# Last mixer: own rows turned behind the third feature tile, own tiles paced among the features, row chains inside the value tiles

## What was changed

The stream's order becomes: features 0 to 3, two `mix_q` tiles, feature 4, two `mix_q`, feature 5, two `mix_fq`, feature 6, two `mix_fq`, feature 7, four `mix_og`, eight value tiles. The own rows are transposed behind the third feature tile, and the gate projection goes ahead of the fifth. The value tiles compute rows for the 256 tokens only; the 16 meta rows are computed by plain fp32 matmuls in four strips (`meta_strips`). The scores, gates and head sums of the own rows are issued between the value tiles (`own_rows`). One output tile and thirteen peer-query tiles now lie outside the ring: three new buffers are loaded once the own rows are picked, seven when the value tiles are done. Further dummy matmuls (`keep_busy`) stand behind the value tiles and around the output tiles. VectorE's and ScalarE's orders follow.

```diff
+AHEAD_FREE, AHEAD_PICKED, AHEAD_SPLIT = 4, 3, 7
+IN_AT = (0, 1, 2, 3, 6, 9, 12, 15) + tuple(range(20, 28))
+OWN_AT = {"mix_q": (4, 5, 7, 8), "mix_fq": (10, 11, 13, 14), "mix_og": (16, 17, 18, 19)}
...
-    add("mix_o", 8)
-    add("peer_q", 2 * KC - AHEAD)
+    add("mix_o", 7)
+    add("peer_q", 2 * KC - AHEAD + 1)
...
             for j in range(8):
+                if j == 4:
...
                 split_columns("mix_in", j, bank, mix_x_hi, mix_x_lo, L2, ...)
...
+                if j == 2:
+                    pe.wait_ge(own_ok, 2)
+                    for c in range(KC):
+                        last = nc.tensor.transpose(ps[:, 2, c * OWNC:(c + 1) * OWNC], xsn[0:OWNC, c * P:(c + 1) * P], ident[0:OWNC, 0:OWNC])
+                    last.then_inc(own_done, 1)
+                for k in (0, 1) if j in (3, 4) else ():
+                    own_queries(2 * (j - 3) + k)
+                for k in (0, 1) if j in (5, 6) else ():
+                    own_fox_queries(2 * (j - 5) + k)
...
+            pe.wait_ge(qrow_ok, 1)                 # transposes of the queries
...
+            own_gate(0)
+            own_gate(1)
+            pe.wait_ge(qrow_ok, 2)
+            nc.tensor.transpose(ps[:, 4, 0:P], fqrow, ident).then_inc(qt_done, 1)
+            pe.wait_ge(fm_free, fmc["pe"])
+            pe.wait_ge(fsq_ok, 1)
+            feature_sums(0)
+            own_gate(2)
+            own_gate(3)
+            pe.wait_ge(fvar_ok, 1)
+            feature_sums(2)
...
+            def meta_strips(w, k, start, stop):
+                for s in range(HPC):
+                    last = nc.tensor.matmul(ps[s * OWN:s * OWN + META, 6, 0:D // HPC], meta_T[:, k, :], w[:, quarter(s)],
+                                            start=start, stop=stop, tile_position=(0, s * OWN))
...
+            def own_rows(k):
+                if k == 0:                          # head rows, forget rows of the own tokens
...
+                if k == 1:                          # decay row; sums of the queries
...
+                if k == 2:                          # mLSTM scores
...
+                if k == 3:                          # forget columns
...
+                if k == 4:                          # attention scores
...
+                if k == 5:                          # turn of the mLSTM weights
...
+                if k == 6:                          # turns of the attention weights
...
-            pe_split_rows(pe, "mix_in", 8, lambda part, k, t: (mix_x_hi, mix_x_lo)[part][:, k, S0[t][0]:S0[t][0] + S0[t][1]],
-                          VB, between)
+            pe_split_rows(pe, "mix_in", 8, lambda part, k, t: (mix_x_hi, mix_x_lo)[part][:, k, S0[t + 1][0]:S0[t + 1][0] + P],
+                          VB, own_rows, strips=lambda k, w_hi, w_lo: (meta_near(k, w_hi, w_lo), meta_far(k)))
+            keep_busy(6, 3)
...
+            split_lo(dve, "mix_in", 8)
+            split_lo(dve, "mix_in", 9)
...
+            split_lo(dve, "mix_in", 10)
...
+            split_lo(dve, "mix_in", 11)
...
+            split_lo(dve, "mix_in", 12)
...
+            split_lo(dve, "mix_in", 13)
...
+            split_lo(dve, "mix_in", 14)
...
+            split_lo(dve, "mix_in", 15)
```

More of the change, by code:

```diff
@@ L332, in build @@
         ahead = [arena[:, at:at + D] for at in (mix_at - 2 * D, mix_at - D, NKEY * SEQ - 6 * D, cand_at)]
+        ahead += [x[:, 0, :], x[:, 1, :], arena[:, NKEY * SEQ - 4 * D:NKEY * SEQ - 3 * D]]
         ahead += [arena[:, mix_at + i * D:mix_at + (i + 1) * D] for i in range(4)]
@@ L504, in build @@
         FM += [("tile", plan["nsa_raw"][0] + j) for j in range(16)]
-        FM += [("tile", plan["mix_k"][0] + j) for j in range(8)] + [("small", 1 + GH)]
+        FM += [("tile", plan["mix_k"][0] + IN_AT[j]) for j in range(4)] + [("small", 1 + GH)]
+        FM += [("tile", plan["mix_k"][0] + IN_AT[j]) for j in range(4, 8)]
         def fm_wait(eng, k):
@@ L557, in at, with own_at @@
             late_ = name == "nsa_in" and tile >= 16
+            if name == "mix_in":
+                return plan["mix_k"][0] + IN_AT[tile]
             return plan[name][0] + tile + (plan["cmp"][1] if late_ else 0)
+        def own_at(name, k):
+            return plan["mix_k"][0] + OWN_AT[name][k]
         def split_hi(act, name, tile):
@@ L585, in split_columns @@
         def split_columns(name, tile, bank, x_hi, x_lo, width=SEQ, first=None):
-            n = plan[name][0] + tile
+            n = at(name, tile)
             w_hi, w_lo = v3(W_HI[name][tile % HI], P), v3(ring_lo[:, n % RING, :], P)
@@ L615, in split_hidden, with pe_split_rows @@
             nc.vector.tensor_tensor(hT_lo[:, buf, :], full, hT_hi[:, buf, :].bitcast(F32), ALU.subtract).then_inc(done, 1)
-        def pe_split_rows(pe, name, first, lhs, banks, between=None, ready=None):
+        def pe_split_rows(pe, name, first, lhs, banks, between=None, ready=None, strips=None):
             for k in range(KC):
-                n = plan[name][0] + first + k
+                n = at(name, first + k)
                 w_hi, w_lo = W_HI[name][(first + k) % HI], ring_lo[:, n % RING, :]
@@ L624, in pe_split_rows @@
                 split_wait(pe, name, first + k)
+                if strips:
+                    strips(k, w_hi, w_lo)
                 for t, pair in enumerate(banks):
@@ L1103, in _, with own_queries @@
             keep_busy(1, 5)
-            for j in range(8):
+            def own_queries(k):
+                if k == 0:
+                    pe.wait_ge(own_ok, 3)
+                n = own_at("mix_q", k)
+                w_wait(pe, n)
+                w = v3(ring[:, n % RING, :], 512)
+                for c in range(2):
+                    for h in range(2):
+                        last = nc.tensor.matmul(q_half(3, h), xo[:, 2 * k + c, :], w[:, c, quarter(h)],
+                                                start=(k == 0 and c == 0), stop=(k == 3 and c == 1), tile_position=(0, 2 * OWN * h))
+                last.then_inc(tile_done, 1)
@@ new lines, in own_fox_queries @@
+            def own_fox_queries(k):
+                n = own_at("mix_fq", k)
+                w_wait(pe, n)
+                w = v3(ring[:, n % RING, :], 512)
+                for c in range(2):
+                    for b in range(HPC):
+                        last = nc.tensor.matmul(strip(4, b, P), xo[:, 2 * k + c, CONVP:OWNC], w[:, c, b * P:(b + 1) * P],
+                                                start=(k == 0 and c == 0), stop=(k == 3 and c == 1), tile_position=(0, b * OWN))
+                last.then_inc(tile_done, 1)
@@ new lines, in own_gate @@
+            def own_gate(k):
+                n = own_at("mix_og", k)
+                w_wait(pe, n)
+                w = v3(ring[:, n % RING, :], 512)
+                for c in range(2):
+                    for h in range(MH):
+                        last = nc.tensor.matmul(ps[h * OWN:(h + 1) * OWN, 5, 0:MD], xo[:, 2 * k + c, CONVP:OWNC], w[:, c, h * MD:(h + 1) * MD],
+                                                start=(k == 0 and c == 0), stop=(k == 3 and c == 1),
+                                                tile_position=(0, h * OWN))
+                last.then_inc(tile_done, 1)
@@ new lines, in _ @@
+            for j in range(8):
+                if j == 4:
+                    bank = fm_begin(pe)
+                    wg2h, wg2l = v3(wg2_hi, 36), v3(wg2_lo, 36)
+                    pe.wait_ge(pool_ok, WG2_OK)
+                    for c in range(KC):
+                        for i, (w, a) in enumerate(((wg2h, mix_x_hi), (wg2l, mix_x_hi), (wg2h, mix_x_lo))):
+                            last = nc.tensor.matmul(ps[0:36, bank, 0:L2], w[:, c, :], a[:, c, :],
+                                                    start=(c == 0 and i == 0), stop=(c == KC - 1 and i == 2))
+                    last.then_inc(small_done, 1)
@@ L1115, in _ @@
                     last.then_inc(own_done, 1)
[L1117 to L1127, removed]
@@ L1128, in _ @@
-            last.then_inc(small_done, 1)
+                if j == 2:
+                    pe.wait_ge(own_ok, 2)
+                    for c in range(KC):
+                        last = nc.tensor.transpose(ps[:, 2, c * OWNC:(c + 1) * OWNC], xsn[0:OWNC, c * P:(c + 1) * P], ident[0:OWNC, 0:OWNC])
[4 more added lines that the diff above has]
+                    own_fox_queries(2 * (j - 5) + k)
@@ L1129, in _, with feature_sums @@
             S0 = [(0, META), (META, P), (META + P, P)]
-            VB = [(6, 7), (2, 3), (4, 5)]
+            VB = [(2, 3), (4, 5)]
             linv = v3(lin, L2)
             headsf = v3(con("heads_f"), P)
[L1134 to L1145, removed]
+            def feature_sums(j0):
+                for j in range(2):
+                    last = nc.tensor.matmul(ps[:, j, 0:L2], con("ones64"), fsall[:, (j0 + j) * L2:(j0 + j + 1) * L2], start=True, stop=True)
+                last.then_inc(fss_done, 1)
@@ new lines, in _ @@
+            pe.wait_ge(qrow_ok, 1)
+            for h in range(2):
```

(176 more changed lines are left out.)

157 lines of the change are left out of this document (61 added, 96 removed).

## What the kernel has to compute

```python
h_res = concat([meta, x])                       # 16 + 256 rows
hn = rmsnorm(h_res, norm_mix)
mq, mk, mv, mo, mi, mf, fq, fk, fv, ff = split(hn @ w_in)
mq, mk = split(silu(causal_dwconv(concat([mq, mk]), conv_qk)))      # 4 taps
y_m = mlstm(mq, mk, mv, mo, mi, mf)             # 4 heads of 128, gated by sigmoid(mo)
y_f = forgetting_attention(fq, fk, fv, ff)      # 8 heads of 64, q and k normed
h_res = h_res + concat([y_m, y_f]) @ w_out
h_res = h_res[:, 16:]
h_res = h_res + peer(rmsnorm(h_res, norm_ffn), w_query, ...)        # top-k experts
```

## Where the time went without the edit

| what | value |
|---|---|
| time, median of 3 runs | 1020.95 us (1020.32 to 1021.82) |
| profiled execution, its own time | 1022.05 us |
| its span on the slowest core (core 1) | 1020.2 us |
| spans of the 8 cores | 1010.3 to 1020.2 us |
| TensorE busy | 848.0 us, 83% |
| VectorE busy | 688.0 us, 67% |
| ScalarE busy | 466.5 us, 46% |
| chain that ended last | TensorE 65%, VectorE 17%, issue 7%, ScalarE 6%, DMA 3% |
| stream tiles into the ring | 241 of 512 KB, median 4.2 us from issue to landing |

### Its profile

One profiled execution on the slowest core, in us unless ns is written; L12 is line 12 of the kernel. 1 busy time (PEld: TensorE's weight loads), 2 busy tenths in 40 slices (PEclk: granted clock), 3 DMA queues, 4 the chain that ended last, 5 costly groups with the idle time before them and its releaser, 6 DMA issues.

```text
span 1020.2 us, 14070 instructions; the slowest of 8 cores (1010.3 to 1020.2 us)
## 1 busy us (share of the span) xinstructions
PE 848.0 (83%) x5544; PEld 704.4 (69%) x5544; DVE 688.0 (67%) x1191; ACT 466.5 (46%) x820; POOL 112.2 (11%) x119
## 2 busy tenths in 40 slices
PE   5999999999999989889999999999999996610000
PEld 5877578999999889657668899999978763200000
DVE  4585457777777888765335777777778554187588
ACT  4464355555555657775545655555564534010000
POOL 1000000000000027200000000000000001047770
PEclk9999999999999999999899999999999996665555
DMA  9455034666666536272005665666653439549994
GB/s 281 121 184 171 15 106 133 181 187 186 188 186 186 177 86 185 82 207 62 1 1 174 194 188 185 186 190 182 187 195 109 126 100 317 211 144 339 334 336 170
DMA packets 48194, 173.22 MB, mean 170 GB/s; under 512 B 5520, under 2 KB 6672, under 8 KB 47744
## 3 DMA queue, kind: packets, MB, share of 16 engines
q1 hardware_dynamic: 36528, 129.85, 42.2%
q0 software_dynamic: 10800, 39.33, 11.5%
q10 hardware_dynamic: 800, 3.14, 1.0%
HBM read 171.12 MB, written 0.13 MB: 168 GB/s over the span
## 4 chain that ended last, share of the span: by engine, by line
PE 65%; DVE 17%; issue 7%; ACT 6%; DMA 3%; another core or an unknown queue 1%; SPq 0%; ACTq 0%; DVEq 0%
PE ps L605 11%; PE ps L592 10%; PE ps L593 10%; PE ps L594 10%; PE ps L629 9%; DVE ring_lo L572 3%; DMA ring<-stream 3%; DVE xn L2265 2%; DVE x L2279 2%; PE ps L1058 1%; PE ps L1287 1%; PE ps L922 1%; PE ps L1032 1%; PE ps L858 1%
## 5 line engine op out<-in xcount | busy, mean ns | idle before, releaser
L592 PE MATMUL ps<-ffn_x_hi,ffn_hi 128*128 128x256 f32 x704 | 198.4, 282 | 2.3 <-DVE ffn_x_lo L471 2.3
L593 PE MATMUL ps<-ffn_x_lo,ffn_hi 128*128 128x256 f32 x704 | 198.5, 282 | 0.0
L594 PE MATMUL ps<-ffn_x_hi,ring_lo 128*128 128x256 f32 x704 | 198.3, 282 | 0.0
L572 DVE TENSOR_TENSOR ring_lo<-ring,ffn_hi 128x1024 fp32r<-128x1024 f32 x132 | 157.5, 1221 | 0.0
L565 ACT ACTIVATE ffn_hi<-ring 128x1024 fp32r<-128x1024 f32 x132 | 138.6, 1053 | 38.8 <-PE ps L605 38.8
L592 PEld LDWEIGHTS ps<-ffn_x_hi,ffn_hi 128*128 128x128 f32 x704 | 133.2, 189 | 4.8 <-issue 3.0
L593 PEld LDWEIGHTS ps<-ffn_x_lo,ffn_hi 128*128 128x128 f32 x704 | 132.7, 188 | 1.8
L594 PEld LDWEIGHTS ps<-ffn_x_hi,ring_lo 128*128 128x128 f32 x704 | 133.1, 189 | 0.0
L1342 ACT ACTIVATE arena<-ps,prm 128x256 f32<-128x256 f32 x88 | 49.7, 565 | 137.0 <-PE ps L594 136.8
L572 DVE TENSOR_TENSOR ring_lo<-ring,early_hi 128x1024 fp32r<-128x1024 f32 x53 | 69.1, 1310 | 45.3 <-ACT early_hi L565 45.0
L1316 PE MATMUL ps<-x,cst 128*32 128x256 f32 x16 | 1.9, 634 | 115.8 <-DVE x L2279 115.8
(11 more groups left out here) (539 smaller groups left out, 1925.2 us busy)
## 6 DMA issues: line engine op xcount, KB each, us to landing
ring<-stream SPq DMA_DIRECT2D x241, 512.0 KB, 4.2
arena<-stream POOLq DMA_DIRECT2D x8, 512.0 KB, 7.7
prm<-params SPq DMA_DIRECT2D x1, 1124.0 KB, 12.6
cst<-consts SPq DMA_DIRECT2D x1, 1033.0 KB, 15.8
x<-x_in ACTq DMA_DIRECT2D x2, 512.0 KB, 5.3
arena<-keys ACTq DMA_DIRECT2D x1, 1024.0 KB, 8.6
early<-stream POOLq DMA_DIRECT2D x2, 512.0 KB, 16.6
arena<-arena SPq DMA_DIRECT2D x4, 128.0 KB, 4.1
```

The costliest lines, as they stand in the source:

```text
L572: nc.vector.tensor_tensor(ring_lo[:, n % RING, :], ring[:, n % RING, :], W_HI[name][tile % HI].bitcast(F32), ALU.subtract).then_inc(lo_ok, 1)
L592: nc.tensor.matmul(ps[:, bank, 0:width], w_hi[:, c, :], x_hi[:, c, :], start=(c == 0), stop=False)
L593: nc.tensor.matmul(ps[:, bank, 0:width], w_hi[:, c, :], x_lo[:, c, :], start=False, stop=False)
L594: last = nc.tensor.matmul(ps[:, bank, 0:width], w_lo[:, c, :], x_hi[:, c, :], start=False, stop=(c == KC - 1))
```

## On the chip

The kernel now needs 0.94% less time.

| | before | after |
|---|---|---|
| time, median | 1021.54 us (8 runs) | 1013.16 us (8 runs) |
| ratio, 95% interval | | 0.9906 (0.9886 to 0.9927) |
| profiled span, slowest core | 1020.2 us (core 1) | 1009.4 us (core 0) |
| spans of the 8 cores | 1010.3 to 1020.2 us | 996.9 to 1009.4 us |

The ratio is 9.6 us of 1021.54; 11.5 were forecast, and the time lies in the range.

The account below looks back on a forecast made before the run. TensorE was taken to wait more than compute, on streamed tiles and row work behind the value tiles. Gains of 37.5 us less costs of 26 gave net 11.5: 1009.5 us, 1000 to 1018 us 8 times in 10.

Parts of the forecast that it names:

- The own tiles' loads: Behind the value tiles, TensorE's wait for the streamed own tiles falls away as they load among the features: 9.7 us gained.
- The row chains: Alternating row work between the first wait's end and the number matmuls hides in the value tiles: 9.6 us gained, 4 paid.
- The long reciprocal ahead of a split: VectorE now has the 6.95 us reciprocal ahead of the split of a value tile: 5 us of cost.
- The third row set: Value tiles drop one of three row sets: 11.2 us gained; the meta strips, 44 matmuls at about 0.07 us, cost 3.
- The output tiles: Resident output tiles end most of the 7.90 us wait at the last one: 5 us gained.
- Six us of waits for the stream: Fifteen more 512 KB tiles, 23 us of transfers, in a stretch whose matmuls grow by about 8: 6 us of cost.
- 8 us of new transposes, copies and head sums: Between features and values, this new work alternates between engines: 8 us of cost.
- The peer queries: Of the 9.72 us of peer queries, a better clock may return 2 us.

## Review

### Why the prediction was right, and which of its steps missed

The direction and the size were right: the forecast was 11.5 us, the runs gave 9.6 us (ratio 0.9906, 0.9886 to 0.9927), and 10.7 us in the stretch from the picking of the own rows to the last peer query (119.4 to 108.6 us, mean of the cores).

**The main cause is the move of the own tiles to among the features, with the buffers and dummies that go with it, and it gains behind the number matmuls** (the first product of the heads, weights times values). With the meta rows put back as a third row set and five of the seven row groups put back behind the value tiles, so that the move, its buffers and the dummies are all that is left, the kernel keeps 6.3 of the 10.7 us, and 5.9 of the 9.6 us of time (1017.1 us, ratio 0.9942). The stretch from the value tiles to the number matmuls falls from 23.1 to 10.5 us, but the one ahead of the values grows by 15.8, so up to the number matmuls the move by itself costs 3.1 us. From there to the last peer query 31.6 us became 22.2: TensorE no longer waits for the last output tile (4.1 us in the mean before), and most output matmuls take 379 ns instead of 634. The loads alone don't do this: with the own tiles not loaded in the kernel before, that stretch fell by only 1.8 us. The other two parts, the row chains among the value tiles and the strips, bring 8.9 us up to the number matmuls and lose 4.5 of them behind. The dummies are no part of it on balance: without them the stretch to the last peer query was 0.6 us shorter, less than the scatter.

Step by step:

- *The own tiles' loads, 9.7 us.* Oversized. With just these loads left out of the kernel before, the stretch fell by 5.5 us and the time by 4.6 (ratio 0.9955), and only 3.7 of it came ahead of the number matmuls. The 9.73 us in the chain of waits was the length of transfers in whose shadow row work and small matmuls ran; TensorE was idle for the own tiles 3.5 us on the slowest core.
- *The row chains, 9.6 us less 4 for their matmuls among the value tiles.* Right in size: with five row groups behind the tiles the way from the picking to the number matmuls was 5.1 us longer. The whole was longer by only 1.1 us, because the peer queries then no longer waited.
- *The long reciprocal ahead of a split, 5 us.* Oversized: it took 6.95 us, but on the slowest core TensorE waited 0.8 us for the split behind it, and 4.5 us for all splits around the value tiles.
- *The third row set, 11.2 us less 3 for the strips.* Oversized: with the meta rows back the value tiles took 3.5 us more and the whole 2.1. The strips were undersized. The forecast priced them by an output tile whose eight records took 1.12 us, as if these were eight matmuls; but the program has four for such a tile, as each of these fp32 matmuls stands twice in the trace (32 peer-query matmuls are 64 records). The 44 strip matmuls took some 5.4 us, 1.42 in each of three value tiles and 0.56 in each of two. Waits for VectorE's splits took another part: 4.5 us with strips, 3.2 with the third row set.
- *The output tiles, 5 us.* About right in sum: the stretch from them to the peer queries fell from 16.4 to 9.9 us. Again the 7.90 us in the chain was not idle time: TensorE waited 3.7 us there on the slowest core (4.1 in the mean), and the rest came from the clock.
- *Six us of waits for the stream and 8 us of new transposes, copies and head sums ahead of the values.* Oversized: the stretch grew by 16.0 us, but some 8 of them are the own tiles' matmuls that moved there (8.2 us busy on core 0). TensorE waited 1.0 us for the stream on the slowest core, at the first value tile.
- *The peer queries, 2 us from a better clock.* **This step failed, with the wrong sign**: they went from 8.9 to 11.3 us. Seven late loads start when the value tiles end, and the three peer tiles in the ring come beside them. Before, these loads started 30.5 us ahead of the peer queries on the slowest core; now it is 16.7, so TensorE arrives before the ring's tiles land, waits (3.6 us on the slowest core, 2.2 in the mean) and meanwhile falls to the lower clock (0.62 in that window). Without the seven loads the peer queries took 6.5 us on every core, and the stretch 103.4 us, 5.2 less.

The oversized gains (own loads, row set) and the peer queries' loss were cancelled by the oversized costs (waits, reciprocal, new row work); that the net was near is luck in that part, not a sign that each term was. The Trainium skill, on the page "DMA: Bandwidth & Descriptors", section "Queues, rings and completion order", says that each DMA engine takes turns between the queues that have work, a packet at a time. The runs fit that, though they don't show the turns: beside the loads on GpSimd's queue the last five ring tiles, on another queue, took a median of 9.3 us to land on core 0, without them 3.8, and the wait of 3.6 us was gone.

What stays open: how the 9.4 us that the move gains behind the number matmuls divide between the output tile outside the ring, the dummies, and the own rows' matmuls and loads that are gone from there. Leaving out the loads alone in the kernel before gave 5.5 us in all, but there the row work still ran behind the value tiles, at a clock of 0.51 to 0.63.

### What to carry to other kernels

Price a wait for a transfer by the engine's idle time, not by the length that the chain of waits gives the transfer: here 9.73 us in the chain were 3.5 us of idle time and 5.5 us of the stretch. When a stretch is shortened, look at once for what is loaded behind it: the transfers that start at its end have less time to land, and the next consumer waits for part of what the shortening gained. So measure a saving at the end of its own stretch too: the row chains brought 5.1 us up to the number matmuls and 1.1 us at the last peer query, since a later wait took the rest.

### What the runs showed of the hardware

A wait for transfers also cost the clock. On core 0 the granted clock was 1.00 (the upper level, 2.4 GHz) up to 867 us and 0.50 (the lower, 1.2 GHz) from 868 to 877; it fell inside a wait of 1.85 us for the first peer tile:

```profile
866.00:867.00 1.00, 0.38 (x7) 0.27 (x5) 0.58 (x2) 0.00 (x0) 0.00 (x0) 1.00 0.95 344
867.00:868.00 1.00, 0.00 (x0) 0.00 (x0) 1.00 (x1) 0.00 (x0) 0.00 (x0) 0.68 0.93 315
868.00:869.00 1.00, 0.77 (x2) 0.22 (x4) 0.02 (x1) 0.00 (x0) 0.00 (x0) 0.50 0.90 332
```

The columns are the window, its length, the busy time of TensorE, its weight loads, VectorE, ScalarE and GpSimd, then the granted clock, the DMA share and GB/s. The peer queries took 6.5 us at the upper level without waits and 13.1 us on that core with them, from the first matmul's start to the last one's. The third tile's matmuls started 5.6 us behind the first one's, where they need under 1 us without waits; from there on the rest took 7.5 us instead of 5.6. So of the 6.6 us some 4.7 went to the tiles' landing and 1.9 to the clock.
